# Moving the in-chunk sum, the decay broadcasts and their partners between the steps of a mixer loop

### Which function is being tuned?

```python
a_cs = jnp.cumsum(dt * A, axis=2)
diff = a_cs[:, :, :, None] - a_cs[:, :, None, :]
decay = jnp.exp(jnp.where(causal[:, :, None, None], diff, -jnp.inf))
cb = jnp.einsum('bcqgn,bcsgn->bcqsg', Cm, Bm).astype(jnp.float32)
w_in = cb[..., None] * decay * dt[:, :, None]
y_diag = jnp.einsum('bcqsgr,bcsgrp->bcqgrp', w_in, x)          # y inside a chunk
...
y_off = jnp.einsum('bcqgn,cbgrpn->bcqgrp', Cm, h_prev) * jnp.exp(a_cs)[..., None]
y = (y_diag + y_off).reshape((b, nc * q) + x.shape[3:])[:, :l]
...
y = y + d_skip.reshape(N_GROUPS, HEADS_PER_GROUP)[..., None] * xs
y = y.reshape(b, l, D_INNER).astype(x.dtype) * jax.nn.silu(z)
y = _rmsnorm(y.reshape(b, l, N_GROUPS, D_INNER // N_GROUPS), ...)
```

### What does the change do?

On TensorE the sum inside a chunk (`y_sum`) moves from the step of `u2` to the end of the step before it, ahead of the convolutions; the part on the carried state stays where it was, as `y_before`. The decay broadcasts (`decay`) move from the start of the step of `u1` into the step in which the unit is `un`, around the last projection, and the group norm's matmuls go ahead of projection 4. ScalarE takes the exponentials of the weights (`decay_w`) as the first thing of a step. VectorE adds the decay arguments of `un` late in the step, and adds the D skip to y (`y_inside`) at its end. GpSimd makes the argument terms of the sample unit (`lbm(s0)`) at the end of the step and not ahead of the gating.

```diff
 # TensorE
             i.then_inc(mm_done.up(('y', u, pr)), 1)
+
+    def y_before(un):
+        u = un.u
+        xc = k.xc[un.i % 2]
         for pr in range(2):
             p = k.take(pe, ('yo', u, pr), k.narrow)
...
             if u2:
-                y_sum(u2)
+                y_before(u2)
             if s2:
                 y_sum_s(s2)
             if u1:
-                decay(u1, (0, 1))
-            if un:
-                proj(un, (0,))
-            if u1:
-                decay(u1, (2, 3))
                 decay_pair(u1, (0, 1))
             if un:
-                proj(un, (1,))
+                proj(un, (0, 1))
...
-            if un:
-                proj(un, (4,))
             if u2:
                 group_norm(u2, k.narrow)
             if s3:
                 group_norm(s3, k.narrow if i < 18 else (7,))
+            if un:
+                proj(un, (4,))
+            if un and i:
+                decay(un, (0, 1))
             if un:
                 proj(un, (5,))
...
+            if un and i:
+                decay(un, (2, 3))
             if s1:
                 y_state(s1, 1)
             if s2:
                 y_state(s2, 3)
+            if u1:
+                y_sum(u1)
             if un:
                 conv(un)
             if s0:
                 conv_s(s0)
+            if i == 0:
+                decay(un, (0, 1, 2, 3))
 # ScalarE
             if u1:
+                decay_w(u1)
                 decay_e(u1)
             if s1:
                 decay_e(s1)
...
-            if u1:
-                decay_w(u1)
-            if s1:
                 decay_w(s1)
 # VectorE
-    def y_out(un):
+    def y_inside(un):
...
+
+    def y_out(un):
+        u, n = un.u, un.n
         for j in range(2):
             dve.wait_ge(mm_done, ('yo', u, j))
...
             if u2:
                 y_out(u2)
-            if u1:
-                decay(u1)
+                y_add(u2)
             if s1:
                 decay(s1)
             if i == 1:
                 dt_one(sb, sb.parts[1])
-            if u2:
-                y_add(u2)
...
+            if un:
+                decay(un)
             if u2:
                 group_norm(u2)
             if s3:
                 group_norm(s3)
+            if u1:
+                y_inside(u1)
 # GpSimd
-            if s1:
-                lbm(s1)
             if un and un.p == 0 and i:
                 diag(sb, un.g)
...
+            if s0:
+                lbm(s0)
             if un and un.p == 0 and un.g:
                 pair_sel(sb, un.g)
```

### What did one profiled run look like?

How to read it: one execution, slowest core, us unless ns; L and a number is a source line. 1 busy time by engine, 2 the same in 40 slices (tenths; PEclk the granted TensorE clock), 3 DMA queues, 4 the chain that set the end, 5 groups by cost and what they waited for, 6 DMA issues and landing times.

```text
span 2411.8 us, 38019 instructions; the slowest of 8 cores (2402.7 to 2411.8 us)
## 1 busy us (share of the span) xinstructions
PE 2249.0 (93%) x13170; PEld 1103.0 (46%) x13170; DVE 1076.8 (45%) x2060; ACT 958.9 (40%) x1729; POOL 645.1 (27%) x664
## 2 busy tenths in 40 slices
PE   6999999998999999999999988898986999999996
PEld 2444444444444444434555444454543555445553
DVE  2121477777722412145221467777776423422134
ACT  3110477888321311145110267777773311311124
POOL 2001145554210000022000127777662100000003
PEclk9999899999999999999999989999987999999998
DMA  9846323342676754667634716787768764443422
GB/s 153 110 64 77 88 27 43 38 51 38 79 90 121 105 71 65 88 138 153 125 52 63 130 54 135 146 162 143 152 157 155 104 117 70 71 70 53 71 45 79
DMA packets 246697, 226.42 MB, mean 94 GB/s; under 512 B 50832, under 2 KB 213104, under 8 KB 246384
## 3 DMA queue, kind: packets, MB, share of 16 engines
q0 software_dynamic: 207248, 139.78, 44.9%
q1 hardware_dynamic: 39264, 84.22, 11.3%
HBM read 323.58 MB, written 40.15 MB: 151 GB/s over the span
## 4 chain that ended last, share of the span: by engine, by line
PE 76%; DVE 8%; ACT 7%; issue 5%; DMA 1%; POOL 1%; SPq 0%; DVEq 0%; ACTq 0%; POOLq 0%
PE bank L363 76%; DVE sb_xn L1210 1%; DVE sb_arena L1396 1%; DVE sb_arena L1372 1%; ACT sb_arena L930 1%; DMA sb_arena<-xT 1%; DVE sb_arena L1210 1%; ACT sb_arena L985 1%; ACT sb_arena L884 1%; ACT sb_arena L807 1%; DVE sb_arena L1325 1%; ACT sb_arena L892 1%; ACT sb_arena L958 1%; DMA sb_arena<-pool 1%; POOL sb_arena L1720 1%
## 5 line engine op out<-in xcount | busy, mean ns | idle before, releaser
L363 PE MATMUL bank<-sb_xn,sb_wsl 128*128 128x512 bf16 (+1 forms) x5232 | 1035.4, 353 | 27.2 <-ACT sb_arena L1028 11.8
L363 PEld LDWEIGHTS bank<-sb_xn,sb_wsl 128*128 128x128 bf16 x5232 | 472.4, 99 | 531.7 <-issue 69.8
L363 PE MATMUL bank<-sb_arena 128*128 128x512 bf16 (+6 forms) x3432 | 527.2, 302 | 73.7 <-ACT sb_arena L985 23.0
L363 PE MATMUL bank<-sb_arena,sb_wsl 128*128 128x512 bf16 (+1 forms) x2096 | 406.0, 349 | 1.1 <-DVE sb_arena L1587 0.9
L363 PEld LDWEIGHTS bank<-sb_arena 128*128 128x128 bf16 (+2 forms) x3432 | 253.6, 100 | 317.3 <-issue 120.9
L1220 DVE TENSOR_TENSOR sb_arena<-bank,sb_arena 128x512 bf16<-128x512 f32 (+1 forms) x220 | 134.2, 611 | 479.7 <-PE bank L363 477.1
L828 ACT ACTIVATE sb_arena<-bank 128x512 f32<-128x512 f32 (+1 forms) x220 | 117.0, 533 | 505.5 <-PE bank L363 474.6
L363 PEld LDWEIGHTS bank<-sb_arena,sb_wsl 128*128 128x128 bf16 x2096 | 190.5, 99 | 200.6 <-issue 3.6
L363 PE MATMUL bank<-sb_xn,sb_arena 128*128 128x512 bf16 (+1 forms) x1168 | 225.9, 349 | 1.7 <-DVE sb_xn L1210 1.5
L807 ACT ACTIVATE sb_arena<-sb_arena 128x512 bf16<-128x512 f32 (+1 forms) x200 | 100.3, 556 | 287.3 <-DVE sb_arena L1232 220.3
L1232 DVE SCALAR_TENSOR_TENSOR sb_arena<-bank,sb_arena 128x512 f32<-128x512 f32 (+1 forms) x80 | 48.9, 611 | 244.8 <-PE bank L363 244.8
(11 more groups left out here) (152 smaller groups left out, 1937.4 us busy)
## 6 DMA issues: line engine op xcount, KB each, us to landing
sb_wsl<-w_gu POOLq DMA_DIRECT2D x25, 1024.0 KB, 17.5
sb_wsl<-w_in POOLq DMA_DIRECT2D x48, 512.0 KB, 12.2
sb_arena<-ssm SPq DMA_DIRECT2D x32, 512.0 KB, 6.8
o_ssm_s<-sb_arena SPq DMA_DIRECT2D x32, 512.0 KB, 7.2
sb_arena<-w_gu POOLq DMA_DIRECT2D x13, 1024.0 KB, 14.5
sb_wsl<-w_d POOLq DMA_DIRECT2D x9, 1024.0 KB, 11.6
sb_wsl<-w_in POOLq DMA_DIRECT2D x32, 256.0 KB, 12.7
hscr<-sb_arena SPq DMA_DIRECT2D x4, 2048.0 KB, 9.8
```

Of the source, the lines that this page charges most:

```text
L363: return e.matmul(out, l, r, start=start, stop=stop)
```

### What were the times without the change?

| | before |
|---|---|
| time, median of 3 (us) | 2413.38 (2409.79 to 2702.61) |
| profiled execution: time / span of its slowest core (us) | 2413.32 / 2411.8 |
| TensorE busy | 2249.0 us, 93% |
| VectorE busy | 1076.8 us, 45% |
| ScalarE busy | 958.9 us, 40% |
| GpSimd busy | 645.1 us, 27% |
| chain that ended last | TensorE 76%, VectorE 8%, ScalarE 7% |

### Did it help?

The edit saved 0.59% of the run time.

The changed kernel takes 2397.1 us (median of 5 runs) against 2411.94 us for the kernel before: a ratio of 0.9941, 95% interval 0.9929 to 0.9953, which is about 14 us less (the two medians lie 14.8 us apart). The forecast was 2394 us in a range of 2380 to 2413 us.

The account below looks back on a forecast made before the run. The prediction took TensorE to set the pace in both mixer loops. Its terms, 23 + 4 - 6 = 21 us less, of which it counted 19, gave 2394 us, in a range of 2380 to 2413 us.

Parts of the forecast that it names:

- its 23.0 us over the span: Mixer loops: TensorE's waits for ScalarE's silu of z before the convolutions, 23.0 us in all, of which nearly all should go.
- From two sides: At the silu wait: over a microsecond of TensorE work fills it, and ScalarE's ln, exp and silu come about 2 us earlier.
- the second side: ScalarE finds its exp arguments ready and the norm's matmuls come earlier, so its silu of z comes about 2 us earlier.
- The D skip's bank waits in the second loop: Second loop: TensorE's waits for the D skip's reads, 4.0 us, should go, as broadcasts no longer take those banks at once.
- 6 us of new waits: Second loop, four banks: the sum inside a chunk waits for VectorE's argument adds, those for GpSimd; some 6 us lost.
- the sum of the terms, 19 us less: Whole kernel: 23 + 4 - 6 = 21 us less, of which the forecast counted 19.
- The strongest way to the other side: Second loop: samples' states delay GpSimd's argument terms; 1.8 us wait in each of 17 steps costs 31 us, giving about 2425 us.

### Why was the prediction right, and where a step of it missed?

**The main cause.** Most of the 14 us came because in the first mixer loop TensorE no longer stands still in the convolutions. That wait stood behind the first of the four convolutions, for a bank that ScalarE's silu of z had to read, and was 1.15 us in each of thirteen steady steps. After the change it is gone, a wait of 0.3 us for VectorE's states has come, a step fell from 19.57 to 18.64 us, and the first loop with its ends gave 12.9 of the 17.2 us that core 0 gained in the profiled executions. Counted between the starts of the matmuls on either side, the old wait cost 1.32 us a step and the new one 0.49 us; that is 0.83 of the 0.93 us. The forecast named this wait, its 23.0 us over the span, and its end, and that step was right: the silu of z is not among TensorE's waits any more.

**From two sides.** The forecast said that the sum inside a chunk fills the gap and that ScalarE comes about 2 us earlier, as its exp table load no longer waits for the arguments. Both happened. That wait of ScalarE, 3.5 us in each steady step of the first loop, is gone, and the table load for the silu of z started 1.70 us ahead of the last projection's last matmul, where it had started 0.36 us behind it (core 0, one steady step of each): 2.06 us earlier. With the sum and its D skip moved alone a step took 18.72 us, and 0.5 us of the wait was left. With the decay work moved alone it took 18.19 us, and nothing of the wait was left; two of its four broadcasts, about 0.4 us, stand in the gap there too, and what they give was not measured apart. The part of the second side that seemed plainest, the norm's matmuls ahead of projection 4, is worth nothing beside the rest: with it undone the step stayed at 18.64 us.

**The D skip's bank waits in the second loop** (4.0 us from 1550 to 1930 us) were to go, and went. Waits for VectorE's product of y and decay, 6.8 us, came in their place; with GpSimd's build of the diagonals put behind the gating they went too.

**The term that missed: 6 us of new waits.** It was too small, and put down to a part of the cause. It was to be the sum inside a chunk waiting for VectorE's argument adds, and those for GpSimd's argument terms. The argument adds did cost TensorE 4.8 us in the second loop, though none of them waited for GpSimd; but the waits on VectorE there came to 28.5 us in all, where they had been 6.8 us. That they did not sink the forecast is because other waits on ScalarE went which it had not counted, those for the copies of projections into the convolution's input: 12.6 us, and 4.7 us for the conv tails that ride with them. These went with the decay work: with the sum moved alone, 12.0 and 4.7 us of them were still there. The old list came to 28.6 us and the new to 28.5 us, so the second loop gained little from the order of work: two steps at full clock went from 50.22 to 49.84 us. That the sum of the terms, 19 us less, came near the measured 14 us is thus luck in part: two errors in the second loop cancelled, and the clock, below, gave what no term had.

**In the first loop** the whole change has a new limit, a chain from ScalarE's copy of x over VectorE's weighing, weights and states to the bank of the fourth broadcast. With ScalarE's two exponentials for the carried state moved behind that copy, the 0.3 us wait a step went (0.49 us between the starts of matmuls), and the step took 18.01 us. So 0.6 us a step, some 9 us, of what the reordering could give was held back there.

**What the rest of the second loop's gain was.** The last twelve steps of the second loop fell from 308.1 to 300.7 us, 7.4 us; six pairs of steps at full clock account for 2.3 us of it (0.38 us each). The other 5 us go with the clock that TensorE was granted: on each of the eight cores it fell four times to the lower level inside these steps before the change, and twice after. The forecast had no such term. That these falls differ because of the new order was not tested.

**The strongest way to the other side**, GpSimd's argument terms holding up TensorE in the second loop for 1.8 us a step, did not come about: those terms release none of TensorE's waits, and VectorE, which takes them in, doesn't wait for them either. What does hold up the second loop a little on GpSimd is another operation. Its build of the diagonals, 3.6 us long, now runs while VectorE adds for the sample: the addition takes 3.12 us instead of 0.42 us. With the diagonals built behind the gating, the addition was back at 0.42 us and VectorE's busy time 30 us lower, but two steps only went from 49.84 to 49.43 us, as the masking of B and the samples' states then came last.

**The whole and its parts.** On cores whose clock was not lowered for the whole execution, moving the sum and the D skip alone gave a median of 2378 us, twice over, where the whole change has 2389 us and the kernel before 2405 us. The decay work alone gave nothing (2406 us): its 1.4 us a step in the first loop are paid back in the second, where the D skip, left at the head of the step, let TensorE wait up to 4.2 us behind the same stretched addition, and the clock fell six times in twelve steps. So with the sum already moved, the decay work gains 0.08 us a step in the first loop and costs about 11 us in all, most of it in the second loop, which took 354.7 us from its first to its last copy of the conv tail with the sum alone and 363.0 us with both. Two steps at full clock took 48.76 us with the sum alone, and 49.84 us with both. Of these 1.08 us the collision of the addition with the diagonals makes up 0.41 us; the rest was not taken apart, and longer waits are only some of it (25.6 us against 23.8 us in the same twelve steps).

### What carries over to other kernels?

A wait at one place may be closed by either of two moves, work put into the gap or the releaser made earlier. Time them apart: here the smaller one gained 26 us and both together 15 us. After such a move, read the chain of waits again before adding to it; the next limit was a copy standing behind two exponentials of 1.06 us in ScalarE's order, and putting it ahead of them gave some 9 us back. In a loop whose engines are all 70 to 80% busy, an order that is right for the steps with one kind of work has to be read again in the steps with more, since an instruction moved off one engine's wait lands beside another engine's long one.

### What did the runs show of the hardware?

VectorE's operations with both operands in SBUF stretch beside GpSimd's. The addition of 128x256 f32 took 3.12 us in the whole change and 3.42 us with the sum left in place, when it began inside GpSimd's 3.61 us tensor_tensor, and 0.42 us otherwise; it ended just behind GpSimd's. An addition of 128x512 f32 took 2.94 us in one case, where 0.69 us is its median. Operations of VectorE that read one operand from a bank kept their time beside the same GpSimd instruction: in the kernel before, all fourteen D skips that ran beside it in the second loop took 0.74 or 0.75 us each, as elsewhere. The Trainium skill (SBUF — State Buffer, Who interferes with whom) says that a VectorE instruction with two SBUF inputs contends with a GpSimd instruction that reads SBUF, and that what they share is an exclusive lock. The trace agrees: the addition, which started second, ended only 0.28 us behind GpSimd's instruction.

The granted clock of the second loop from 1460 to 1760 us, in stretches of 20 us. Kernel before, core 0 (busy us of each engine, then PEclk, DMA share and GB/s); only the stretches below 1.00 are shown:

```profile
1480.00:1500.00 20.00, 17.60 (x131) 9.42 (x129) 15.79 (x36) 12.46 (x27) 15.33 (x12) 0.91 0.38 115
...
1580.00:1600.00 20.00, 17.60 (x137) 9.62 (x136) 15.37 (x37) 14.41 (x29) 12.95 (x10) 0.97 0.46 129
1600.00:1620.00 20.00, 18.93 (x137) 9.80 (x136) 12.23 (x22) 13.18 (x25) 14.47 (x20) 0.94 0.95 169
...
1700.00:1720.00 20.00, 18.93 (x134) 9.72 (x135) 13.91 (x32) 12.20 (x24) 14.66 (x20) 0.91 0.78 152
...
1740.00:1760.00 20.00, 17.66 (x112) 8.80 (x110) 15.50 (x37) 14.14 (x27) 15.33 (x15) 0.91 0.34 96
```

Kernel after, core 0, likewise:

```profile
1480.00:1500.00 20.00, 18.50 (x122) 9.36 (x125) 17.55 (x41) 14.34 (x25) 18.23 (x22) 0.91 0.45 108
...
1620.00:1640.00 20.00, 17.83 (x120) 9.74 (x120) 17.85 (x39) 16.04 (x33) 14.07 (x11) 0.91 0.41 120
```

The first list has four falls (the second and third row are one), the other two. In rows of 2 us the clock reads 0.50 in such a fall, the lower of its two levels, 1.2 GHz; a fall begins in a step in which TensorE had just waited, in the kernel before with 0.41 us busy in the 2 us ahead of it, in the kernel after behind two waits of 0.9 us within 4 us. A step of the second loop with such a fall took 27.8 to 28.0 us in the kernel after, and 26.2 us without, but the step behind it was shorter, 22.8 us against 23.7 us, so a fall cost that pair 0.8 to 0.9 us. In the kernel before it cost a pair 1.4 to 2.0 us. A fall thus costs time beyond the wait ahead of it. How many there will be does not follow from the sum of the waits: with the diagonals built behind the gating, TensorE's waits for other engines came to 25.4 us in the same twelve steps, where the whole change has 25.6 us, and the clock fell there not once, against twice.
